# Input rows and first weights loaded in column halves over two queues, and two q transposes one unit later

**Profile.** How to read it: one execution, slowest core, us unless ns; L and a number is a source line. 1 busy time by engine, 2 the same in 40 slices (tenths; PEclk the granted TensorE clock), 3 DMA queues, 4 the chain that set the end, 5 groups by cost and what they waited for, 6 DMA issues and landing times.

```text
span 301.5 us, 4387 instructions; the slowest of 8 cores (297.6 to 301.5 us)
## 1 busy us (share of the span) xinstructions
PE 289.8 (96%) x1661; PEld 253.8 (84%) x1661; DVE 228.9 (76%) x391; ACT 174.5 (58%) x293; POOL 5.9 (2%) x20
## 2 busy tenths in 40 slices
PE   4899999999999999999999999999999999999992
PEld 2688988888999999999999988888888888888881
DVE  0696656998889598979798989999995548646615
ACT  1677536546576768686765666955975443533420
POOL 1120000000000000000000000000000000000001
PEclk9799999999999999999999999999999999999998
DMA  6989552473644443334444444334468563453003
GB/s 145 335 257 319 210 185 96 148 272 129 222 163 186 139 141 139 142 139 151 150 161 168 173 166 152 141 139 142 166 231 277 179 255 145 148 221 121 0 0 140
DMA packets 8516, 51.22 MB, mean 170 GB/s; under 512 B 1328, under 2 KB 1456, under 8 KB 2864
## 3 DMA queue, kind: packets, MB, share of 16 engines
q1 hardware_dynamic: 8352, 50.95, 48.0%
q10 hardware_dynamic: 144, 0.00, 0.0%
HBM read 49.90 MB, written 1.05 MB: 169 GB/s over the span
## 4 chain that ended last, share of the span: by engine, by line
PE 87%; DVE 7%; DMA 2%; ACT 1%; issue 1%; DVEq 0%; POOLq 0%; POOL 0%; ACTq 0%
PE ring_ps L349 27%; PE ring_ps L340 22%; PE ring_ps L326 15%; PE side_ps L349 7%; PE ring_ps L426 3%; PE side_ps L458 3%; PE side_ps L483 2%; DVE w_lo L807 2%; PE side_ps L469 2%; DMA gpre_cols<-g_pre 2%; DVE att L804 1%; DVE qu L807 1%; PE side_ps L383 1%; DVE kk L807 1%; PE ring_ps L364 1%
## 5 line engine op out<-in xcount | busy, mean ns | idle before, releaser
L601 ACT ACTIVATE w_hi<-w_raw 128x1024 fp32r<-128x1024 f32 x90 | 93.8, 1055 | 61.3 <-PE ring_ps L349 35.1
L807 DVE TENSOR_TENSOR w_lo<-w_raw,w_hi 128x1024 fp32r<-128x1024 f32 x90 | 108.8, 1220 | 16.6 <-ACT w_hi L601 16.0
L340 PE MATMUL ring_ps<-h_both,w_hi 128*128 128x512 f32 x192 | 69.3, 398 | 0.0
L349 PE MATMUL ring_ps<-w_hi,h_both 128*128 128x512 f32 x176 | 55.8, 392 | 0.0
L340 PE MATMUL ring_ps<-h_both,w_lo 128*128 128x256 f32 x192 | 49.8, 280 | 0.0
L326 PE MATMUL ring_ps<-h_both,w_hi 128*128 128x258 f32 x256 | 46.1, 282 | 0.0
L340 PEld LDWEIGHTS ring_ps<-h_both,w_hi 128*128 128x128 f32 x192 | 35.8, 188 | 6.5
L326 PEld LDWEIGHTS ring_ps<-h_both,w_hi 128*128 128x128 f32 x256 | 39.3, 188 | 0.3
L349 PEld LDWEIGHTS ring_ps<-w_hi,h_both 128*128 128x128 f32 x176 | 33.0, 188 | 6.8
L340 PEld LDWEIGHTS ring_ps<-h_both,w_lo 128*128 128x128 f32 x192 | 36.3, 189 | 1.3
L326 PE MATMUL ring_ps<-h_both,w_lo 128*128 128x258 f32 x128 | 36.1, 282 | 0.0
(11 more groups left out here) (122 smaller groups left out, 403.0 us busy)
## 6 DMA issues: line engine op xcount, KB each, us to landing
w_raw<-weights SPq DMA_DIRECT2D x44, 1024.0 KB, 4.9
x_rows<-x SPq DMA_DIRECT2D x2, 512.0 KB, 7.6
w_raw<-weights SPq DMA_DIRECT2D x2, 512.0 KB, 11.1
out<-zc SPq DMA_DIRECT2D x4, 256.0 KB, 2.1
zc<-x SPq DMA_DIRECT2D x1, 512.0 KB, 14.2
prob<-g_post SPq DMA_DIRECT2D x1, 512.0 KB, 7.3
mask<-masks SPq DMA_DIRECT2D x1, 384.0 KB, 6.4
rope<-tables SPq DMA_DIRECT2D x1, 192.0 KB, 5.7
```

The costliest lines, as they stand in the source:

```text
L340: ins = nc.tensor.matmul(dst, w, moving, start=kt == 0 and n == 0, stop=kt == KT - 1 and n == 1)
L349: ins = nc.tensor.matmul(dst, left[:, kt, cols], w[:, a, :], start=kt == 0 and n == 0, stop=kt == KT - 1 and n == 2)
L601: return nc.scalar.activation(dst, src, ACT.Copy)
L807: return nc.vector.tensor_tensor(dst, a, b, ALU.subtract)
```

**Timings so far.**

- time, median of 3 runs: 303.11 us (302.17 to 303.15)
- the profiled execution: 303.26 us, span 301.5 us on the slowest core
- spans of the eight cores: 297.6 to 301.5 us
- busy: TensorE, VectorE, ScalarE, GpSimd: 96%, 76%, 58%, 2%
- the chain that ended last: TensorE 87%, VectorE 7%, DMA 2%, ScalarE 1%
- the gain's load, 4 KB, issue to landing: 6.9 us
- the loads of the two tiles, 512 KB each, issue to landing: 7.6 us
- the first two weight units, 512 KB each, issue to landing: 11.1 us

**Task.**

```python
h = rmsnorm(x, g_pre)
proj = jnp.einsum('btd,de->bte', h, w_in)
xc, bg, cg, zc, q, k, v, za, ga, gb = jnp.split(proj, SPLIT_IDX, axis=-1)

ua = jax.nn.silu(zc) * short_gated_conv(xc, bg, cg, w_conv)   # width 3, causal, per channel
ya = jnp.einsum('btc,cd->btd', ua, w_proj_conv)

q, k = rope(q), rope(k)                                       # 16 query heads, 2 key/value heads of 64
ub = jax.nn.silu(za) * sliding_window_attention(q, k, v, sinks)   # window 128, a sink logit per head
yb = jnp.einsum('bta,ad->btd', ub, w_proj_attn)

merged = jax.nn.sigmoid(ga) * ya + jax.nn.sigmoid(gb) * yb
y = jnp.einsum('btd,de->bte', merged, w_out)
return x + rmsnorm(y, g_post)
```

**Patch.** The rows of tiles 1 and 2 and the first two weight units are loaded as left and right halves of their columns, the left ones by SyncE as before, the right ones by ScalarE. The gain's load, which stood first in ScalarE's list, now stands behind the right half of the first tile. The waits on these loads count two arrivals. On VectorE the second half of the second tile is normalised before the second half of the first tile's low part, no longer after it. The third and fourth q transposes, with their two copies and two subtractions, come one unit later on TensorE, ScalarE and VectorE.

```diff
@@ -67,6 +67,9 @@
 USE_GB = USE_ZA + KT
 USE_YAB = USE_GB + 2 * TT
 USE_MERGED = USE_YAB + 4 * TT
+
+
+Q_TURNS = [Q + 7, Q + 9, Q + 12, Q + 14]
 
 
 def scores_after(step):
@@ -265,6 +268,15 @@
         block = ctx.enter_context(nc.Block())
 
 
+        def load_x_half(engine, t, half):
+            cols = slice(half * HALF, (half + 1) * HALF)
+            engine.dma_start(input_rows(t)[:, cols], x[t * P:(t + 1) * P, cols]).then_inc(x_loaded[t], 16)
+
+        def load_unit_half(engine, unit, half):
+            cols, first = slice(half * HALF, (half + 1) * HALF), unit * COLS + half * HALF
+            engine.dma_start(w_raw[:, 0, unit, cols], weights[PAIRS[0], :, first:first + HALF])\
+                .then_inc(first_loaded[unit], 16)
+
         @block.sync
         def _(sp):
             def load_pair(pair):
@@ -274,11 +286,10 @@
             def load_x(t):
                 sp.dma_start(input_rows(t), x[t * P:(t + 1) * P, :]).then_inc(x_loaded[t], 16)
 
-            for n in range(TT):
-                load_x(TILE_ORDER[n])
-            for unit in range(2):
-                sp.dma_start(w_raw[:, 0, unit, :], weights[PAIRS[0], :, unit * COLS:(unit + 1) * COLS])\
-                    .then_inc(first_loaded[unit], 16)
+            load_x_half(sp, TILE_ORDER[0], 0)
+            load_x_half(sp, TILE_ORDER[1], 0)
+            load_unit_half(sp, 0, 0)
+            load_unit_half(sp, 1, 0)
             load_pair(1)
             load_x(TILE_ORDER[2])
             load_pair(2)
@@ -542,8 +553,8 @@
                     transpose_q(0)
             for s in range(SLABS):
                 slab_unit(GA[1] + s, s, USE_GA[1], h_hi, h_lo, own_cols)
-                if s in (0, 2):
-                    transpose_q(1 + s // 2)
+                if s in (0, 3):
+                    transpose_q(1 + s // 3)
             for unit in range(CONV, ZA):
                 c, which = divmod(unit - CONV, 4)
                 use = USE_CONV + unit - CONV
@@ -552,7 +563,7 @@
                     feature_unit(unit, bank(use)[:, 0:T + 2], slice(HALO - 2, HALO + T))
                 else:
                     wide_unit(unit, use)
-                if unit == CONV:
+                if unit == CONV + 1:
                     transpose_q(3)
                 attention(unit)
             for unit in range(ZA, GB):
@@ -605,7 +616,7 @@
                     return
                 pair = unit // 2
                 if pair == 0:
-                    act.wait_ge(first_loaded[unit], 16)
+                    act.wait_ge(first_loaded[unit], 2 * 16)
                 else:
 
                     act.wait_ge(w_loaded[pair % RAW_PAIRS], 16 * (pair // RAW_PAIRS + (pair % RAW_PAIRS > 0)))
@@ -622,7 +633,7 @@
                     act.wait_ge(unit_done, unit + 1 - (unit > KV_LAST))
 
             def input_squares(t):
-                act.wait_ge(x_loaded[t], 16)
+                act.wait_ge(x_loaded[t], 2 * 16 if t > 0 else 16)
                 nc.scalar.activation(x_normed_rows[t], input_rows(t), ACT.Square, scale=D ** -0.5,
                                      accum_out=x_mean[:, t:t + 1]).then_inc(x_mean_ready, 1)
 
@@ -732,7 +743,11 @@
                 nc.scalar.activation(conv_rows[:, n, :], y_bank(half, t), ACT.Square, scale=D ** -0.5,
                                      accum_out=y_mean[:, half, t:t + 1]).then_inc(y_mean_ready, 1)
 
+            load_x_half(act, TILE_ORDER[0], 1)
             act.dma_start(gpre_cols[:, :], g_pre).then_inc(gpre_loaded, 16)
+            load_x_half(act, TILE_ORDER[1], 1)
+            load_unit_half(act, 0, 1)
+            load_unit_half(act, 1, 1)
             input_squares(TILE_ORDER[0])
             input_squares(TILE_ORDER[1])
             for half in range(2):
@@ -760,8 +775,8 @@
                 last = now - 1
                 if now == Q + 3:
                     k_hi()
-                if now in (Q + 7, Q + 9, Q + 11, Q + 13):
-                    q_hi((now - Q - 7) // 2)
+                if now in Q_TURNS:
+                    q_hi(Q_TURNS.index(now))
                 if now == CONV:
                     gate_sigmoids(0, 1)
                 for u in range(STEPS):
@@ -1031,9 +1046,9 @@
             for half in range(2):
                 input_norm(0, half)
             input_norm(1, 0)
-            for half in range(2):
-                input_lo(0, half)
+            input_lo(0, 0)
             input_norm(1, 1)
+            input_lo(0, 1)
             weights_lo(0)
             input_lo(1, 0)
             weights_lo(1)
@@ -1056,8 +1071,8 @@
                 last = now - 1
                 if now == Q + 3:
                     k_lo()
-                if now in (Q + 7, Q + 9, Q + 11, Q + 13):
-                    q_lo((now - Q - 7) // 2)
+                if now in Q_TURNS:
+                    q_lo(Q_TURNS.index(now))
                 for u in range(STEPS):
                     if now - scores_after(u) == 8:
                         probs_lo(u)
```

**Estimate beforehand.** The prediction took the kernel to be bound by TensorE's stream, so the end moves with its start plus small holes. Terms: 0.6 + 0.33 + 0.2 = 1.1 us, so 302.0 us, range 300.4 to 303.5.

**After the run.** Slower: a run takes 0.66% more time than it did.

The changed kernel takes 304.59 us (median of 10 runs) against 303.05 us for the kernel before on the same chip: a ratio of 1.0066 (95% interval 1.004 to 1.0091), slower. The profiled execution took 306.42 us, at the upper end of the runs compared (303.87 to 306.56).

A forecast was written before the change was run, and what follows sets the result against it.

The forecast's parts named there:

- TensorE's stream behind the start: TensorE after its first real products: hardly waits, only 0.2 us ahead of a q transpose, so an earlier start moves the end.
- The two smaller terms: VectorE normalisation moved ahead of one subtraction, so low weights are used sooner, 0.33 us; later q transposes remove a 0.2 us wait.
- two queues that fill side by side may close part of that: Loads at the start: two queues partly make up the slow early transfer rate, 0.6 us estimated from a possible 2.5 us.
- The slow early stretch: Transfers up to the first tile's landing: 173 GB/s in the fifth microsecond against 408 in 12 to 14.
- The way to the other side: Early loads: if packet time goes by count, not bytes, rows and gain land about 1.7 us later, giving 304.3 us.

**Why the prediction was wrong.**

I predicted 302.0 us (300.4 to 303.5), faster. It came out at 304.59 against 303.05, slower.

**What held.** TensorE's stream behind the start is a fixed length: 279.3 to 280.0 us from the first low-weight product of its third weight unit to the end, on every core before and after. All that the change does, but for 0.2 us at the q transposes, it does in the first 25 us.

**The two smaller terms were right in sign and too small.** The prediction took 0.33 us for the exchange on VectorE and 0.2 us for the later q transposes. With these alone and the loads as before, the kernel took 301.63 us against 302.8, ratio 0.9963: about 1.1 us. In the profiles, one execution of each, the stretch behind the start is 0.29 us shorter (279.70 to 279.41, mean of the cores), and the way from the second tile's landing to that product 0.57 us shorter (12.42 to 11.85); the remaining 0.3 us is an earlier landing, with which these parts have nothing to do.

**The step that failed: "two queues that fill side by side may close part of that", 0.6 us won at the loads.** They lost about 3 us: 301.63 us without the split loads, 304.59 with them. The first tile did land earlier, by 0.3 us in the mean over the cores (5.5 to 5.2 us). But the first product does not go by the first tile. It needs the gain, and in the lists of TensorE and ScalarE it stands behind the second tile's transposes and square as well; on the slowest core ScalarE stood idle 6.81 us until that tile was there. Gain and second tile came 1.5 and 2.7 us later (gain 5.7 to 7.2, second tile 7.6 to 10.3). I had looked at the first landing in the row of loads and counted the rest as the same megabyte. The slow early stretch that two queues were to fill was the slowest core's: 173 GB/s in the fifth microsecond, 252 in the mean of the cores, and 201 with the change.

**The main cause is the 4 KB load of the gain between the right halves in ScalarE's queue.** With its load left out and all else as changed, the kernel took 301.48 us (ratio 0.9961); with all halves in SyncE's queue and the gain alone in ScalarE's, 301.32 us (0.9951). So neither the halves nor the second queue cost anything by themselves. With the gain in ScalarE's queue each right half behind it falls one place behind its left half: the second tile's right half landed behind the first weights' left half on all eight cores, 0.2 to 1.7 us, though it is needed first, and the second weights' right half behind the whole second pair. And the gain itself, now behind half a tile, landed 0.2 to 1.0 us behind the second tile's left half, not with the first tile. Either delay is enough. With the gain at the head of ScalarE's queue it was early and the second tile late (the first too on some cores): 304.64 us. On two cores where only the second tile was late, at 11.1 us, when SyncE issued its loads a little later, the spans were 303.1 and 302.6 us. With the gain issued by GpSimd the second tile was early and the gain late: 304.18 us.

**Why one place is not settled.** Behind half a tile or at the head of ScalarE's queue, and whether the halves beside it had 128 packets of 2 KB or 64 of 4 KB, the gain took the place of one load. That can be read as turns: a load of one queue, then one of the other. The Trainium skill, page "DMA: Bandwidth & Descriptors", section "Queues, rings and completion order", says that each transfer engine goes round the queues it has work for and drains a group of about 9 to 17 descriptors of one before it turns to the next. The landings agree, but the trace's rows carry no number of the engine, so no run here shows the turns themselves. A plainer reading is left beside it, that loads land in the order of their issue: an issue takes 0.4 to 0.5 us on either engine, and behind the gain's, the second tile's right half was issued together with the first weights' left half, at 1.70. A small load of 12 KB put opposite the gain in SyncE's queue brought the median core from 301.8 to 299.5 us (299.7 before); issuing SyncE's loads 0.15 to 0.25 us later brought it to 299.8. Both edits also put off SyncE's issue of the first weights, to 2.16 and 1.86, so they fit either reading. Yet 12 of 96 and 20 of 88 executions of one core still had the long span, and one such core makes the time: 304.25 and 304.57 us. On one of them the right half issued at 1.70 landed at 11.1, behind weights issued at 2.16 (10.6), which neither reading gives. What decides there stays open.

**A gain from the second queue was never there.** With one queue and with two (the gain left out, so that VectorE did not even wait for it) the times are 301.32 and 301.48 us. The same page of the Trainium skill, section "Issuing engines are not separate DMA queues", says that loads issued by different engines run on the same 16 transfer engines and that a second issuer saves no more than issue time. These two runs agree with it.

**The way to the other side was named with the right time, by luck, and the wrong reason.** The prediction gave 304.3 us if an early packet's time went by count and not by bytes. One queue with the same halves of 2 KB took 301.32 us, so packets are not the reason. The half of that sentence that held, that "the rows and the gain behind them land" late (the second tile's rows by 2.7 us, the gain by 1.5), should have been a term of the sum: a wait that ends last had been put behind 256 KB and given up its place ahead of the loads needed later.

**What to carry to other kernels.**

Before a load is moved to a second queue, write down the landing order that the first products need, and where each load will stand in each queue; the one that ends a wait last must not lose a place to one needed later. A load of 4 KB took the place of one of 256 KB here. And where the slowest of eight cores is the metric, an order that holds on seven cores in eight (all but 12 of 96) holds too seldom: look at the spans of all cores, not at the median alone.

**What the runs showed of the hardware.**

- At its usual pace a packet of 2 KB took 84 ns, of 4 KB 159 ns and of 8 KB 309 ns (medians of the trace's single transfers up to 16 us), so halving them costs 3% of the rate from 8 to 4 KB and 5% from 4 to 2. Into a destination of 64 of the 128 partitions a 4 KB packet took 228 ns.
- The slow stretch of the transfers, in which 74 GB/s were moved between 6 and 7 us on the slowest core, is there before and after the change and with one queue; most of it lies at 5 to 9 us. In the mean of the eight cores 150 to 226 GB/s were moved in each of these microseconds before, 116 to 214 with the change and 164 to 218 with one queue, against 374 to 408 from 12 to 13 us. Its cause was not tried.
- An idle TensorE can pay twice. On the slowest core it waited 2.0 us for the second tile, and then ran transposes and fill products at a granted clock of 0.63 and 0.52: the chain, in order of time, shows 0.85 us for each group there. On core 6 it waited 2.3 us for the same tile, and the granted clock stayed at 1.00.

```profile
1.70 11.59 DMA x_rows<-x
...
15.40 0.76 DVE gates L839
16.16 0.04 issue
16.20 0.85 PE side_ps L394 x4
17.06 0.85 PE ring_ps L375 x2
```

The chain before, on its slowest core, at the full clock:

```profile
12.34 0.47 PE ring_ps L364 x2
12.81 0.45 PE side_ps L383 x4
...
15.31 0.66 PE side_ps L383 x4
```

So the four groups here (two of fill products, two of transposes, 0.85 us each) cost some 1.1 to 1.6 us more: twice 0.38, and twice 0.19 to 0.40.
